# Sixteen single heads against batches of head pairs over exact key ranges, with part of the in-projection between the batches

## The diff under test

The heads are worked in batches. A batch holds one query chunk of 64 for n pairs of heads, the two heads of a pair on partitions 0 to 63 and 64 to 127, and only the keys that the chunk sees: for SWA 8 batches of 4 pairs with 64 or 128 keys; for CA 12 batches, of 4 pairs with 64 or 128 keys and of 2 pairs with 192 or 256. No mask is added. The first batches begin after three (SWA) or four (CA) units of q and k and some V units; the other tiles of the in-projection stand between the batches (`IN_STEP`, `V_STEP`), on TensorE between the transposes of a batch and its product with V. `OUT_STEP` is empty: all out tiles stand behind the last batch. The CA bias is loaded for all heads at once, in two transfers on GpSimd's queue after the store; the SWA bias is made by GpSimd. Bias, logits and turned weights lie in another buffer (`xdt`). The units come in another order. In the diff below, removed lines that the listing above shows are left out.

```diff
+N_FIRST = {SWA: 3, CA: 4}
+UNIT_AT = {SWA: (0, 1, 2, 5, 3, 4), CA: (0, 1, 2, 3, 8, 9, 4, 5, 6, 7, 10, 11)}
+BATCHES = {SWA: [(c, 4 * h, 4, 64 if c == 0 else P) for h in range(2) for c in range(4)],
+           CA: [(c, 4 * h + q, n, CH * (c + 1)) for h in range(2) for c, n in ((0, 4), (1, 4), (2, 2), (3, 2)) for q in range(0, 4, n)]}
+IN_STEP = {SWA: {0: (6,), 1: (7,), 2: (8, 9)}, CA: {0: (8, 9), 1: (10, 11), 2: (12, 13), 3: (14, 15)}}
+V_STEP = {SWA: {}, CA: {4: (10, 11)}}
+OUT_STEP = {SWA: {}, CA: {}}
...
-        bias = take(2 * SC).rearrange("p (g c) -> p g c", g=2)
-        lg = take(2 * SC).rearrange("p (g c) -> p g c", g=2)
-        pT = take(2 * SC).rearrange("p (g c) -> p g c", g=2)
-        hst = take(2 * 16).rearrange("p (g c) -> p g c", g=2)
+        v_mid = take(T)
+        hst = take(2 * 6 * 4).rearrange("p (b n k) -> p b n k", b=2, n=6)
+        nsink = take(AH // 2)
...
+        bias = xdt[:, 0, :].rearrange("p (c j) -> p c j", j=T)
+        lg = xdt[:, 1, 0:1024].rearrange("p (b c) -> p b c", b=2)
+        pT = xdt[:, 1, 1024:2048].rearrange("p (b c) -> p b c", b=2)
...
+        def batch(L, i):
+
+            c, p0, n, w = BATCHES[KINDS[L]][i]
+            return c, p0, n, w, batch0[L] + i, i % 2, 4 if 2 * i < len(BATCHES[KINDS[L]]) else 0
+
+        def heads_done(L, ct):
+
+            return batch0[L] + len(BATCHES[KINDS[L]]) // (2 if ct < 4 else 1)
...
-            def relative_bias():
-
-                sp.wait_ge(S["rev_out"], 16)
-                sp.wait_ge(S["bias_sb"], 8)
-                for h in range(AH):
-                    if h >= 2:
-                        sp.wait_ge(S["max_sb"], AH + h - 1)
-                    b = h % 2
-
-                    for q0, width, col in ((0, CH, 0), (CH, P, 0), (P, 3 * CH, P), (3 * CH, T, P)):
-                        src = bass.AP(rev_dram.tensor, h * CH * 384 + 255 - q0, [[383, CH], [1, width]])
-                        sp.dma_start(bias[q0 % P:q0 % P + CH, b, col:col + width], src).then_inc(S[f"bias_in{b}"], 16)
...
+                def v_half(n, tt):
+
+                    pg = pg0 + UNIT_AT[kind].index(n)
+                    if tt == 0:
+                        unit_wait(u0 + n)
+                        pe.wait_ge(S["proj_free"], pg - 3)
+                    w = unit(u0 + n, KT)
+                    for k in range(KT):
+                        t = pe.matmul(ps[pg % 4][:, tt * T:tt * T + T], xT[:, k, tt * P:tt * P + P], w[:, k, :],
+                                      start=k == 0, stop=k == KT - 1)
+                    if tt == 1:
+                        t.then_inc(S["v_ready"], 1)
+
+                def scores(i):
+
+                    c, p0, n, w, g, b, base = batch(L, i)
+                    if i >= 2:
+                        pe.wait_ge(S["max_sb"], g - 1)
+                    if i == 0:
+                        pe.wait_ge(S["proj_free"], pg0 + N_FIRST[kind])
+                    if i == n_batch // 2:
+                        pe.wait_ge(S["proj_free"], pg0 + N_IN[kind])
+                    key0 = CH * max(c - 1, 0) if kind == SWA else 0
+                    for k in range(n):
+                        kc = (p0 + k) // 2 if kind == SWA else p0 + k
+                        for e in range(2):
+                            rows = slice(DH * e, DH * e + DH)
+                            t = pe.matmul(ps[base + b][rows, k * w:k * w + w], qT[rows, p0 + k, c * CH:c * CH + CH], kT[rows, kc, key0:key0 + w],
+                                          start=True, stop=True)
+                    t.then_inc(S["s_ps"], 1)
+
+                def turn_p(i):
+
+                    c, p0, n, w, g, b, base = batch(L, i)
+                    pe.wait_ge(S["p_sb"], g + 1)
+                    if i > 0:
+                        pe.wait_ge(S["pt_sb"], g)
+                    at = 0
+                    for k in range(n):
+                        for r in range(0, w, P):
+                            rows = min(P, w - r)
+                            t = pe.transpose(ps[base + 2][0:rows, at:at + P], lg[:, b, k * w + r:k * w + r + rows], ident[:])
+                            at += P
+                    t.then_inc(S["pt_ps"], 1)
+
+                def pv(i):
+
+                    c, p0, n, w, g, b, base = batch(L, i)
+                    pe.wait_ge(S["pt_sb"], g + 1)
+                    if i > 0:
+                        pe.wait_ge(S["o_sb"], g)
+                    if i == 0:
+                        pe.wait_ge(S["proj_free"], pg0 + (4 if kind == SWA else 6))
+                    o = ps[base + 3]
+                    if kind == SWA:
+                        vw = (v[:, 0, :], v[:, 0, :], v_mid, v[:, 1, :])[c]
+                        for kv in range(2):
+                            col = DH * (p0 // 2 + kv)
+                            for e in range(2):
+                                rhs = pT[0:w, b, 256 * kv:256 * kv + 256].rearrange("r (p q) -> r p q", q=P)[:, :, DH * e:DH * e + DH]
+                                t = pe.matmul(o[DH * e:DH * e + DH, P * kv:P * kv + P], vw[0:w, col:col + DH], rhs, start=True, stop=True)
+                    else:
+                        tiles = (w + P - 1) // P
+                        for k in range(n):
+                            for r in range(tiles):
+                                rows = min(P, w - r * P)
+                                for e in range(2):
+                                    h = 2 * (p0 + k) + e
+                                    at = P * (k * tiles + r) + DH * e
+                                    t = pe.matmul(o[DH * e:DH * e + DH, CH * k:CH * k + CH], v[0:rows, r, h * DH:h * DH + DH],
+                                                  pT[0:rows, b, at:at + CH], start=r == 0, stop=r == tiles - 1)
+                    t.then_inc(S["o_ps"], 1)
+
...
+                for n in range(N_FIRST[kind]):
                     project_in(L, n)
+                if kind == CA:
+                    v_half(8, 0)
+                    v_half(8, 1)
+                v_half(5 if kind == SWA else 9, 0)
                 scores(0)
+                v_half(5 if kind == SWA else 9, 1)
+                for i in range(n_batch):
+                    if i + 1 < n_batch:
+                        scores(i + 1)
+                    turn_p(i)
+                    for t in IN_STEP[kind].get(i, ()):
+                        in_tile(L, t // 2, t % 2, pg0 + UNIT_AT[kind].index(t // 2))
+                    for n in V_STEP[kind].get(i, ()):
+                        v_half(n, 0)
+                        v_half(n, 1)
+                    if i in OUT_STEP[kind]:
+                        operands(OUT_STEP[kind][i])
+                        out_part(OUT_STEP[kind][i], 0)
+                        out_part(OUT_STEP[kind][i], 1).then_inc(S["tile_used"], 1)
+                    pv(i)
...
+                def exponentials(i):
+
+                    c, p0, n, w, g, b, base = batch(L, i)
+                    act.wait_ge(S["max_sb"], g + 1)
+                    if kind == SWA:
+                        act.activation(hst[:, b, 3, 0:n], hst[:, b, 2, 0:n], ACT.Exp)
+                    for k in range(n):
+                        ins = act.activation(lg[:, b, k * w:k * w + w], lg[:, b, k * w:k * w + w], ACT.Exp, bias=hst[:, b, 1, k:k + 1],
+                                             accum_out=hst[:, b, 4, k:k + 1])
+                    ins.then_inc(S["exp_sb"], 1)
+
+                def take_p(i):
+
+                    c, p0, n, w, g, b, base = batch(L, i)
+                    act.wait_ge(S["pt_ps"], g + 1)
+                    if i >= 2:
+                        act.wait_ge(S["o_ps"], g - 1)
+                    src = ps[base + 2]
+                    if w == 192:
+                        both = (pT[:, b, :].rearrange("r (k a q) -> r k a q", k=2, a=2), src[:, :].rearrange("r (k a q) -> r k a q", k=2, a=2))
+                        act.activation(both[0][:, :, 0, :], both[1][:, :, 0, :], ACT.Copy)
+                        ins = act.activation(both[0][0:CH, :, 1, :], both[1][0:CH, :, 1, :], ACT.Copy)
+                    else:
+                        rows = min(w, P)
+                        ins = act.activation(pT[0:rows, b, :], src[0:rows, :], ACT.Copy)
+                    ins.then_inc(S["pt_sb"], 1)
+
+                def take_o(i):
+
+                    c, p0, n, w, g, b, base = batch(L, i)
+                    act.wait_ge(S["o_ps"], g + 1)
+                    act.activation(oT[:, p0:p0 + n, c * CH:c * CH + CH], ps[base + 3][:, 0:n * CH].rearrange("p (k q) -> p k q", q=CH),
+                                   ACT.Copy).then_inc(S["o_sb"], 1)
+
...
+                    take_unit(n)
+                if kind == CA:
+                    take_unit(8)
+                exponentials(0)
+                take_unit(5 if kind == SWA else 9)
+                for i in range(n_batch):
+                    if i > 0:
+                        take_o(i - 1)
+                    take_p(i)
+                    if i + 1 < n_batch:
+                        exponentials(i + 1)
```

(181 more changed lines are left out.)

151 lines of the change are left out of this document (23 added, 128 removed).

## What the kernel has to compute

```python
def swa_mixer(x, w_in, sinks, w_out):       # 16 heads of 64, 4 key/value heads
    q, k, v = jnp.split(x @ w_in, [H * Dh, (H + KV) * Dh], axis=-1)
    ...
    # a query of chunk c sees the keys of chunks c-1 and c
    scores = jnp.einsum("bcqhgd,bckhd->bchgqk", q, kb).astype(f32) * (Dh ** -0.5)
    scores = scores - slopes[:, :, None, None] * dist
    scores = jnp.where(valid[None, :, None, None, None, :], scores, -jnp.inf)
    probs = jax.nn.softmax(jnp.concatenate([scores, sink], axis=-1), axis=-1)[..., :-1]
    out = jnp.einsum("bchgqk,bckhd->bcqhgd", probs.astype(v.dtype), vb)
    return out.reshape(b, s, H * Dh) @ w_out

def chunk_attn_mixer(x, w_in, rel_bias, w_out):   # 16 heads of 64, each with its own keys
    q, k, v = jnp.split(x @ w_in, 3, axis=-1)
    rel = jnp.clip(pad + qi - kj, -(CHUNK - 1), CA_REL_CLIP) + (CHUNK - 1)
    bias = rel_bias[:, rel].astype(f32)
    def one_chunk(c):                       # a query of chunk c sees chunks 0 to c
        sc = jnp.einsum("bqhd,bkhd->bhqk", qc, kc).astype(f32) * scale + bias
        p = jax.nn.softmax(jnp.where(valid, sc, -jnp.inf), axis=-1)
        return jnp.einsum("bhqk,bkhd->bqhd", p.astype(vc.dtype), vc)
    ...
    return out.reshape(b, s, H * Dh) @ w_out
```

## Baseline

| | before |
|---|---|
| time, median of 3 runs | 1398.12 us |
| the profiled execution's own time | 1395.32 us |
| its span | 1393.6 us |
| TensorE (PE) busy | 1280.2 us, 92% |
| VectorE (DVE) busy | 641.8 us, 46% |
| ScalarE (ACT) busy | 538.8 us, 39% |
| mean granted TensorE clock | 0.918 |
| granted clock, slices 13 and 14 of 40 (418 to 488 us) | 0.9, 0.5 |
| granted clock, slices 22 to 24 (732 to 836 us) | 0.9, 0.5, 0.5 |

### One profiled run, no edit

The page is one execution under the profiler, slowest core; times in us unless marked ns, Lnnn a source line. Parts: engine busy times, 40 slices in busy tenths (PEclk is TensorE's granted clock), DMA queues, the critical chain, the costliest instruction groups (busy, mean ns, idle before and its releaser), DMA issues.

```text
span 1393.6 us, 18985 instructions
## 1 busy us (share of the span) xinstructions
PE 1280.2 (92%) x7334; PEld 910.5 (65%) x7334; DVE 641.8 (46%) x1264; ACT 538.8 (39%) x1013; POOL 89.9 (6%) x185
## 2 busy tenths in 40 slices
PE   7999898999987888999898889999899989989995
PEld 7999766744385457444597447644499987675442
DVE  5985576411264446111551445311379767751114
ACT  4554653422244333322341334322255546523221
POOL 2000332000010000000000000000000004310000
PEclk9999899899997568999999559999999999989998
DMA  7445215699831007799482115699634440185991
GB/s 289 161 173 180 86 38 196 284 364 418 368 133 49 1 30 302 307 416 421 156 258 98 42 54 226 251 414 421 288 124 175 159 174 35 62 331 228 415 420 53
DMA packets 47230, 299.68 MB, mean 215 GB/s; under 512 B 6755, under 2 KB 10019, under 8 KB 12067
## 3 DMA queue, kind: packets, MB, share of 16 engines
q1 hardware_dynamic: 44864, 291.00, 53.3%
q0 software_dynamic: 1984, 7.01, 2.0%
q10 hardware_dynamic: 290, 0.44, 0.1%
HBM read 295.81 MB, written 2.62 MB: 214 GB/s over the span
## 4 chain that ended last, share of the span: by engine, by line
PE 82%; DVE 9%; ACT 5%; issue 4%; POOL 1%; DMA 1%; ACTq 0%; POOLq 0%; DVEq 0%
PE ps L421 21%; PE ps L714 16%; PE ps L741 8%; PE ps L696 5%; PE ps L562 4%; PE ps L751 4%; PE ps L433 3%; PE ps L604 2%; PE ps L640 2%; PE ps L623 2%; PE ps L671 2%; DVE tile_lo L1153 2%; PE ps L622 2%; PE ps L661 1%; PE ps L538 1%
## 5 line engine op out<-in xcount | busy, mean ns | idle before, releaser
L421 PE MATMUL ps<-xt_parts,tile_hi 128*128 128x256 f32 x1696 | 314.9, 286 | 10.0 <-DVE tile_lo L1153 5.3
L421 PEld LDWEIGHTS ps<-xt_parts,tile_hi 128*128 128x128 f32 x1696 | 269.0, 194 | 12.8 <-issue 5.1
L853 ACT ACTIVATE tile_hi<-ring 128x1024 fp32r<-128x1024 f32 x154 | 162.9, 1061 | 245.2 <-PE ps L421 163.8
L1153 DVE TENSOR_TENSOR tile_lo<-ring,tile_hi 128x1024 fp32r<-128x1024 f32 x154 | 189.1, 1229 | 121.3 <-ACT tile_hi L853 121.1
L421 PE MATMUL ps<-xt_parts,tile_lo 128*128 128x256 f32 x848 | 241.4, 285 | 0.0
L714 PE MATMUL ps<-ring,xg 128*64 128x512 f32 x1024 | 225.4, 593 | 0.0
L714 PEld LDWEIGHTS ps<-ring,xg 128*64 128x64 f32 x1024 | 73.3, 137 | 144.3 <-issue 142.6
L421 PEld LDWEIGHTS ps<-xt_parts,tile_lo 128*128 128x128 f32 x848 | 164.3, 194 | 0.0
L1536 DVE TENSOR_TENSOR y_lo<-ps,y_hi 128x512 fp32r<-128x512 f32 x64 | 44.3, 692 | 194.6 <-ACT y_hi L1066 194.6
L741 PE MATMUL ps<-ring,hT 128*64 128x512 f32 x512 | 116.9, 598 | 3.8 <-ACT hT L1061 3.8
L562 PE MATMUL ps<-tile_hi,lhs_parts 128*128 128x512 f32 x256 | 96.2, 419 | 12.6 <-DVE x L1361 8.0
(11 more groups left out here) (244 smaller groups left out, 1832.2 us busy)
## 6 DMA issues: line engine op xcount, KB each, us to landing
ring<-in_moe_w SPq DMA_DIRECT2D x192, 1024.0 KB, 9.8
ring<-in_ssd_w_in SPq DMA_DIRECT2D x40, 1024.0 KB, 4.9
ring<-in_ssd_w_out SPq DMA_DIRECT2D x16, 1024.0 KB, 4.9
ring<-in_ca_w_in SPq DMA_DIRECT2D x12, 1024.0 KB, 11.9
ring<-in_swa_w_in SPq DMA_DIRECT2D x6, 1024.0 KB, 12.4
ring<-in_swa_w_out SPq DMA_DIRECT2D x4, 1024.0 KB, 5.0
ring<-in_ca_w_out SPq DMA_DIRECT2D x4, 1024.0 KB, 4.9
ln_gb<-in_ln_ffn_g POOLq DMA_DIRECT2D x4, 512.0 KB, 8.5
```

Source lines behind the costliest of these rows:

```text
L421: t = pe.matmul(ps[pg % 4][:, c * T:c * T + T], w[:, c, k * P:k * P + P], xt_parts[:, part, k, :], start=i == 0 and m == 0, stop=i == KT - ...
L853: act.activation(hi, w, ACT.Copy).then_inc(S["tile_hi"], 1)
L1153: dve.tensor_tensor(lo, w, hi.bitcast(F32), ALU.subtract).then_inc(S["tile_lo"], 1)
```

## A guess before measuring

The prediction took a slow, strictly serial stage to bound the kernel where the change acts. Minus 45 us in layer 1 and minus 22 in layer 2 sum to minus 67, less a few for unseen waits: 1335 us, range 1312 to 1356.

## On the chip

New time over old: 0.9515, so faster.

The changed kernel took 1329.51 us, median of 4 runs (1324.95 to 1336.36), beside 1397.92 us for the kernel before on the same chip (1395.87 to 1400.06). The ratio is 0.9515, with a 95% interval of 0.947 to 0.9559: 68.4 us less. The profiled execution took 1336.36 us, the longest of the four, with a span of 1334.2 us beside 1393.6.

The account below looks back on a forecast made before the run.

Parts of the forecast that it names:

- a slow, strictly serial stage: Head stages of both attention layers: claimed bound by serial work, TensorE counted busy 63 and 62 us at clock near 0.5.
- a batch's logits, exponentials and weights in line: Chain of one batch on VectorE and ScalarE: 1.6, 1.7 and 1.1 us, about 4.5; TensorE needs 4 to 5.
- Layer 1, forecast to save 45 us: Layer 1 from in-projection through heads: claimed 68 us in place of 113, minus 45.
- the batches with tiles and without: Layer 1 behind the first batch: seven batches at 4.6 us plus 6 us for the tiles between.
- Three units and half of V: Layer 1 ahead of the first batch: 18 us for three units plus 3.5 for half of V.
- the drain: End of each layer's batches: claimed 3.5 us in layer 1 and 3.5 in layer 2.
- Layer 2, forecast to save 22 us: Layer 2 from in-projection through heads: claimed 130 us in place of 152, minus 22.
- The steps with tiles: Layer 2, batches with in-projection tiles between: claimed 4 steps of 8.5 us with two tiles each.
- the V step: Layer 2, the step with two V units between batches: claimed 16 us.
- The batches behind it: Layer 2, batches behind the step with two V units: claimed 7 x 4.8 us.
- The bias as a wait: Layer 2: the bias waits for the whole store, 19.9 us, and two more transfers; claimed to add 8 us.
- The rival: Gaps hold TensorE at half clock through tiles and V units, batches of 6.5 us: about 1403 us; chance of slower 0.03.

## Afterwards

### Why the prediction was right, and the terms that were off

The measured time, 1329.5 us, lies within 0.5% of the 1335 us forecast and well inside its range. The main cause of the gain is the batches: with the batches alone, and the in-projection whole ahead of them, the kernel took 1342.95 us, 53 us less than before; the interleaving added 13 us. A batch with the work of two heads takes 4.63 us of passes on VectorE and ScalarE, where two single heads took 9.2 us on average (18.31 us for four). The exact key ranges, which save four batches in layer 2, are part of the batches' share, with some 14 us. How the rest divides between fewer instructions, fewer columns and a wait of ScalarE at every fourth head (about 2.8 us each time), which the batches don't have, wasn't tried.

- **What bounded the head stages.** The forecast said: a slow, strictly serial stage, with TensorE counted busy but at half clock. That is so in the trace. A head passed through TensorE, VectorE, ScalarE, VectorE, TensorE, ScalarE and TensorE again in 3.55 to 3.88 us, with about 2.8 us more at every fourth head; with the lead-in and the wait for the last output it is 4.9 on average. When three dense products a head raised the granted clock from about 0.5 to 0.84 and 0.88, the two layers lost only 7 of their 262 us, net of what those products cost, and the kernel took 1386.6 us. From one SWA head's logits to the next head's, VectorE and ScalarE had 3.55 us of serial passes, so the half clock cost little. By the groups of four heads whose clock was up (17.0 us in place of 18.3 in layer 1, 14.8 to 16.0 in place of 17.9 in layer 2) it is an estimated 5 us in layer 1 and 8 to 12 in layer 2, of the 67 that the two layers gained.
- **What a batch costs.** One SWA batch holds as much work as two heads. The forecast took a batch's logits, exponentials and weights in line, 1.6 + 1.7 + 1.1, about 4.5 us, and 4.6 in the sum, and put TensorE beside it with 4 to 5 us at half clock. The mechanism and the size were both right. In the kernel with the batches alone a batch of 128 keys took 4.63 us at a granted clock of 1.00 and 4.63 at 0.63, so VectorE and ScalarE set it. At half clock the loop through all engines and both buffers is just as long, 9.64 us for two batches, and a batch near the end of the layer took 5.0 us by it.
- **Layer 1, forecast to save 45 us, saved 41.5.** The first batch (5 and 5.3 us) and the batches with tiles and without (38.2 and 38.0) held. Three units and half of V were put at 21.5 us and took 24.0, where the trace has 3.1 us of copies of K on ScalarE ahead of its next split of a tile, and TensorE waiting behind it; the drain took 4.2 in place of 3.5.
- **Layer 2, forecast to save 22 us, saved 25.5, by errors of both signs.** The length after was put at 130 us and was 123.5; the length before was taken as 152, where the same cut gives 149.0. The steps with tiles were put at 34 us and took 31.8, the V step at 16 and took 15.9. The batches behind it were sized too high, at seven times 4.8 us: from the first transposes behind the V step to the last there are six intervals of 3.9, 23.3 us in place of 33.6, and a drain of 4.1 in place of 3.5. A CA batch has no sink and in most batches two exponentials, and was priced like an SWA batch. Against that the sum left out the first batch (5.3 us), and had 35 us for units and V ahead, which took 37.0.
- **The bias as a wait.** The forecast added 8 us because the bias now waits for its whole store and two more transfers. That step failed as it was put: no batch waited for the bias, whose last transfer landed at about 687 us, ahead of the first logits at 690.6. The same store hurt elsewhere. The weight transfers took 15.6 us each beside it, the first V unit is now used soon after its ring slot comes free, and TensorE stood still for 6.2 us. With the store cut to 24 KB (and the bias read from a weight array, without waiting for a long store) units landed in 5.4 us, the hole was gone, and layer 2 took 6.9 us less. It is luck that these 6.9 us are near the 8 of the forecast. Without the hole and the slow V products behind it, but with the bias landing when it did, the first logits could have begun some 8 us sooner and would have waited an estimated 5 us for the bias after all. The Trainium skill, in "DMA: Bandwidth & Descriptors", section "Issuing engines are not separate DMA queues", says that transfers started by different engines run on the same 16 DMA engines and interleave. By that rule a store on GpSimd's queue delays loads on SyncE's; the two traces agree, with 15.6 and 5.4 us.
- **What the exact ranges gave.** With padded ranges, and 16 batches in place of 12 in layer 2, the kernel took 1349.99 us. The two layers account for 14 of the 20 us more. In layer 2 all of it lies where batches stand alone, since the steps with tiles kept their 31.8 us, and a padded batch took 3.58 us, so the price is that of the four more batches. The other 6 us lie in stretches that the edit doesn't touch.
- **The rival didn't come.** It was that gaps between batches would hold TensorE at half clock through the interleaved tiles and V units, for about 1403 us. The granted clock was 1.00 in all steps that hold tiles or V units between batches; among the batches it fell, to 0.68 and 0.85 on average, only in those behind these steps.

### What to carry to other kernels

A stage that passes small pieces round several engines is priced by the number of trips: put more work into each trip first. Then compare its two loops: the passes of the engines that work by turns, and the loop that closes over all engines and both buffers. The longer one sets the time, and a faster clock of an engine helps only if it is in that one. Filling the gaps of such a stage with other products gained less than the length of what was moved, here 11 to 13 us for some 49: a step with two tiles grew from about 4 us to 8, and 6.2 us went to the wait for a weight unit. Work that is moved forward comes closer to the landing of its operands: look at what else shares the DMA engines in that stretch, and keep bulky side traffic out of it.

### What the runs showed of the hardware

- Paired products on separate halves of the array overlap. Sixteen records of 64*64 with 128 columns, the two heads of each pair on partitions 0 to 63 and 64 to 127, took 1.04 us at full clock. In the same kernel sixteen records of 128*128 with 256 columns took 3.65 us, by which sixteen of 128 columns one after the other would take an estimated 1.8 us. The Trainium skill, in "TensorEngine Tiling (Array Packing)", section "Key Properties", states that different tiles can execute weight loads and products in parallel; this trace agrees, with an estimated factor of 1.7 for two.
- The mean clock over a head stage rose from about 0.5 to 0.84 and 0.88 with three products of 128x512 a head, though TensorE was already counted busy for 80% of that stage (63.5 of 78.9 us). In the out-projection of layer 1 behind it the mean clock was 1.00 in place of 0.86. So a stage of small products that is counted busy for 80% can still run at half clock.
- A wait of 6.2 us had a second price: the granted clock was 0.70 in it and 0.87 in the V products behind it, which took 12.2 us in place of 10.3.
